# A conformer, neighbourhood-attention and expert block: q and k projected by token rows, attention's element-wise work shared out differently

**Profile.** The page is one execution under the profiler, slowest core; times in us unless marked ns, Lnnn a source line. Parts: engine busy times, 40 slices in busy tenths (PEclk is TensorE's granted clock), DMA queues, the critical chain, the costliest instruction groups (busy, mean ns, idle before and its releaser), DMA issues.

```text
span 1921.2 us, 31618 instructions
## 1 busy us (share of the span) xinstructions
PE 1820.5 (95%) x8283; PEld 1266.2 (66%) x8284; DVE 1197.3 (62%) x1889; ACT 712.3 (37%) x1223; POOL 339.5 (18%) x348
## 2 busy tenths in 40 slices
PE   6999977898999999998999999999999999999998
PEld 5787754586778845543666666666666666666665
DVE  4479997677432224644657778566676676688664
ACT  5113226611511112201435455434344444365442
POOL 0000000000000010110223333232333332333232
PEclk9999989999999999999999999999999999999999
DMA  5201101011131131412677889867686787789972
GB/s 183 78 11 44 49 28 39 7 33 50 33 135 46 33 148 66 184 47 97 233 222 251 289 301 353 274 194 255 204 299 220 257 277 262 255 294 357 319 240 32
DMA packets 105382, 321.84 MB, mean 168 GB/s; under 512 B 15472, under 2 KB 56560, under 8 KB 80368
## 3 DMA queue, kind: packets, MB, share of 16 engines
q1 hardware_dynamic: 75056, 241.89, 33.3%
q0 software_dynamic: 27968, 70.84, 15.6%
q10 hardware_dynamic: 2304, 8.39, 1.1%
HBM read 295.88 MB, written 56.62 MB: 183 GB/s over the span
## 4 chain that ended last, share of the span: by engine, by line
PE 88%; DVE 5%; ACT 4%; issue 2%; DMA 1%; SPq 0%; ACTq 0%; DVEq 0%
PE ps L388 27%; PE ps L405 17%; PE ps L933 13%; PE ps L962 6%; PE ps L851 5%; PE ps L878 5%; PE ps L375 5%; DVE conv_u L557 3%; PE ps L951 3%; ACT probs L498 2%; PE ps L1025 1%; PE ps L395 1%; PE ps L365 1%; ACT probsT L506 1%; DMA o_raw<-w_conv_out 1%
## 5 line engine op out<-in xcount | busy, mean ns | idle before, releaser
L405 PE MATMUL ps<-main,rest 128*128 x736 | 335.8, 599 | 14.6 <-issue 14.3
L388 PE MATMUL ps<-w_hi,x_hi 128*128 (+1 forms) x752 | 304.2, 405 | 7.1 <-issue 6.8
L433 DVE TENSOR_TENSOR w_lo<-main,w_hi (+1 forms) x256 | 296.0, 1217 | 4.8 <-ACT w_hi L427 4.8
L388 PE MATMUL ps<-w_hi,x_lo 128*128 (+1 forms) x752 | 295.7, 393 | 0.0
L388 PE MATMUL ps<-w_lo,x_hi 128*128 (+1 forms) x752 | 294.7, 392 | 0.0
L427 ACT ACTIVATE w_hi<-main (+1 forms) x256 | 256.6, 1059 | 12.9 <-SPq L293 12.3
L405 PEld LDWEIGHTS ps<-main,rest 128*128 128x128 f32 x736 | 132.4, 190 | 157.3 <-issue 156.9
L817 POOL DMA_INDIRECT out<-rest x92 | 157.5, 1712 | 383.8 <-DVE rest L1457 272.4
L665 DVE SCALAR_TENSOR_TENSOR rest<-rest,ps 128x256 f32<-128x256 f32 x93 | 61.9, 666 | 178.0 <-ACT rest L537 178.0
L655 DVE TENSOR_TENSOR x_lo<-ps,x_hi 128x512 fp32r<-128x512 f32 x188 | 121.0, 685 | 78.4 <-ACT x_hi L513 78.4
L311 POOL DMA_INDIRECT rest<-h_rows,rest x96 | 101.6, 1058 | 377.6 <-issue 257.9
(11 more groups left out here) (213 smaller groups left out, 2675.1 us busy)
## 6 DMA issues: line engine op xcount, KB each, us to landing
main<-w_gate SPq DMA_DIRECT2D x64, 1024.0 KB, 5.2
main<-w_up SPq DMA_DIRECT2D x64, 1024.0 KB, 7.8
main<-w_down SPq DMA_DIRECT2D x64, 1024.0 KB, 10.0
g_raw<-w_in SPq DMA_DIRECT2D x16, 512.0 KB, 3.8
x_first<-x SPq DMA_DIRECT2D x8, 512.0 KB, 7.8
ag_raw<-w_in SPq DMA_DIRECT2D x8, 512.0 KB, 7.2
qk_raw<-w_in SPq DMA_DIRECT2D x8, 512.0 KB, 3.6
wo_sb<-w_o SPq DMA_DIRECT2D x1, 4096.0 KB, 13.5
```

Source lines behind the costliest of these rows:

```text
L388: mm = pe.matmul(ps[2 + par][:, :], xp[:, cols], gu_cols(wp, e, k), start=(k == 0 and i == 0), stop=(k == KD - 1 and i == 2))
L405: mm = pe.matmul(ps[4 + n][:, :], hsT2[par][:, P * k:P * k + P], dn_cols(e, k, n), start=(k == 0), stop=(k == KF - 1))
L433: dve.tensor_tensor(w_lo[:, bass.ds((e % 2) * GU + j * PIECE, PIECE)], raw_gu[:, bass.ds((e % NGU) * GU + j * PIECE, PIECE)], w_hi[:, bass ...
```

**Timings so far.**

| what | us |
|---|---|
| time before, median of 3 (lowest, highest) | 1920.94 (1914.4, 1922.49) |
| the profiled execution: its time, its span | 1923.03, 1921.2 |
| 0.0 to 120.4: norm, transposes, conv inputs | 120.4, TensorE busy 102.31 |
| 120.4 to 227.5: q and k | 107.1, TensorE busy 107.10 |
| 227.5 to 271.5: v | 44.0, TensorE busy 39.50 |
| 271.5 to 281.0: into the attention | 9.5, TensorE busy 4.16 |
| 281.0 to 381.0: attention | 100.0, TensorE busy 82.38, VectorE 68.96, ScalarE 66.02, GpSimd 2.42 |
| 381.0 to 673.5: 32 gate and output steps | 292.5, TensorE busy 281.06 |
| 673.5 to 1921.0: w_o, router, experts | 1247.5, TensorE busy 1203.98 |

**Task.**

```python
def rms_norm(x, g):
    y = x * lax.rsqrt(jnp.mean(x * x, axis=-1, keepdims=True) + EPS)
    return y * g
...
def neighbourhood_attention(q, k, v, rpb):       # tokens are 16 rows x 64 columns
    ...
        sc = jnp.einsum('bqhd,biqjhd->bhqij', q_r, k_win) * scale   # keys of an 8 x 16 window
        sc = sc + bias[None]
        p = jax.nn.softmax(sc.reshape(b, N_HEADS, GRID_W, win_h * WIN_W), axis=-1)
        return jnp.einsum('bhqij,biqjhd->bqhd', p, v_win)
...
    h = rms_norm(x, norm_mix_g)
    proj = h @ w_in
    a, glu_gate, q, k, v, g_a, g_b = jnp.split(proj, SPLITS, axis=-1)
    y_conv = conformer_conv(a, glu_gate, conv_dw_w, conv_dw_b, conv_ln_g, conv_ln_b, w_conv_out)  # 31 taps
    q = rms_norm(q.reshape(heads), q_norm_g)     # per head, 64 wide
    k = rms_norm(k.reshape(heads), k_norm_g)
    y_attn = neighbourhood_attention(q, k, v, rpb) @ w_attn_out
    merged = sigmoid(g_a) * y_conv + sigmoid(g_b) * y_attn
    x = x + merged @ w_o
    x = x + moe_ffn(rms_norm(x, norm_ffn_g), ...)   # 64 experts, 8 per token
```

**Change tried.**

- The order of the projections is v, k, q. k and q are computed by token rows (128 tokens x 512 channels); the squares are summed by VectorE along the free axis, the root and the reciprocal are taken of 128x8 values, and four TensorE transposes and a scaling ScalarE copy turn each tile to channel-major. Each of the three weights is loaded whole.
- The taps are spread as 25, 28, 31 and 9 over the conv inputs, v, k and q, and the attention (before: 27, then 16 in q and k and 32 in v, and 9), and LN_STEP goes from 10 to 7.
- In the attention GpSimd scales the probabilities, and ScalarE and VectorE each copy one of the two transposed tiles; the values of a unit wait for both.
- The load of w_o (4,096 KB) moves from behind gate weights 8 to behind gate weights 11 on the same queue.
- ScalarE runs one Sqrt before its first input arrives.

```diff
...
-        LN_STEP = 10
+        LN_STEP = 7
...
+        def qk_tmps(i):
+
+            tmp = (k_tmp, q_tmp)[i // NT]
+            return tmp[i % 2], tmp[2 + i % 2]
...
                 if u >= 1:
-                    pe.wait_ge(s["pT_ev"], 2 * u + hh - 1)
...
             if u >= 2:
                 pe.wait_ge(s["o_ev"], u - 1)
-            for hh in range(2):
-                pe.wait_ge(s["pT_ev"], 2 * u + hh + 1)
-                for i in range(n):
+            pe.wait_ge(s["pT_evA"], u + 1)
+            pe.wait_ge(s["pT_evD"], u + 1)
+            for i in range(n):
+                for hh in range(2):
                     c0 = P * a + HD * hh
                     mm = pe.matmul(ps[6 + u % 2][HD * hh:HD * hh + HD, 0:P], v_rows[:, first + i, c0:c0 + HD],
                                    probsT[(2 * u + hh) % 4][:, P * i:P * i + P], start=(i == 0), stop=(i == n - 1))
...
+        def k_split_hi(act, j):
+            act.wait_ge(s["kw_in"], 16)
+            act.activation(K_PIECES[j][0], wk_raw[:, K_PIECES[j][1]:K_ENDS[j]], ACT.Copy).then_inc(s["k_w_hi"], 1)
+
+        def k_split_lo(dve, j):
+            at, end = K_PIECES[j][1], K_ENDS[j]
+            dve.wait_ge(s["k_w_hi"], j + 1)
+            dve.tensor_tensor(wk_lo[:, at:end], wk_raw[:, at:end], K_PIECES[j][0], ALU.subtract).then_inc(s["k_w_lo"], 1)
...
-            for hh in range(2):
-                act.wait_ge(s["pT_done"], 2 * u + hh + 1)
-                act.activation(probsT[(2 * u + hh) % 4][:, 0:P * n], ps[4 + hh][:, 0:P * n], ACT.Copy).then_inc(s["pT_ev"], 1)
+            act.wait_ge(s["pT_done"], 2 * u + 1)
+            act.activation(probsT[2 * u % 4][:, 0:P * n], ps[4][:, 0:P * n], ACT.Copy).then_inc(s["pT_evA"], 1)
...
+        def copy_pT_dve(dve, u):
+            n = keys_of(u % BANDS)[1]
+            if u >= 2:
+                dve.wait_ge(s["o_done"], u - 1)
+            dve.wait_ge(s["pT_done"], 2 * u + 2)
+            dve.tensor_copy(probsT[(2 * u + 1) % 4][:, 0:P * n], ps[5][:, 0:P * n]).then_inc(s["pT_evD"], 1)
...
-        def normalise(dve, u):
-            n = keys_of(u % BANDS)[1]
+        def row_inverse(dve, u):
             c = 2 * u % 8
             dve.wait_ge(s["p_ready"], 2 * u + 2)
             dve.reciprocal(st[:, 96 + c:98 + c], st[:, 88 + c:90 + c]).then_inc(s["rowinv_ready"], 1)
-            dve.wait_ge(s["rowinv_ready"], u + 1)
+
+        def normalise(pool, u):
+            n = keys_of(u % BANDS)[1]
+            c = 2 * u % 8
+            pool.wait_ge(s["rowinv_ready"], u + 1)
             for hh in range(2):
                 pr = probs[(2 * u + hh) % 6][:, 0:P * n]
-                dve.tensor_scalar(pr, pr, st[:, 96 + c + hh:97 + c + hh], None, ALU.mult).then_inc(s["pn_ready"], 1)
+                pool.tensor_scalar(pr, pr, st[:, 96 + c + hh:97 + c + hh], None, ALU.mult).then_inc(s["pn_ready"], 1)
...
             sp.wait_ge(s["h_ready"], NT)
             sp.dma_start(halves(wv_raw, KD), w_in_k[:, :, V0:V0 + D_ATTN]).then_inc(s["vw_in"], 16)
             load_ag(sp, 2)
             load_ag(sp, 3)
-            for c in range(2, 2 * PAIRS):
-                load_qk(sp, c)
+            sp.wait_ge(s["ag_done"], 2 * NC)
+            sp.dma_start(halves(wk_raw, KD), w_in_k[:, :, K0:K0 + D_ATTN]).then_inc(s["kw_in"], 16)
             sp.wait_ge(s["v_done"], NT)
+            sp.dma_start(halves(wq_raw, KD), w_in_k[:, :, Q0:Q0 + D_ATTN]).then_inc(s["qw_in"], 16)
+            sp.wait_ge(s["qk_ev"], 2 * NT)
             load_gate(sp, 0)
             load_gate_out(sp, 0)
             load_gate(sp, 1)
             sp.wait_ge(s["s_biased"], 2 * BANDS * (PAIRS - 1))
             load_gate_out(sp, 1)
-            for c in range(2, KD + 1):
+            for c in range(2, 2 * KD - 4):
                 load_gates(sp, c)
-
-            sp.wait_ge(s["m_done"], 2 * KD)
             sp.dma_start(wo_sb, w_o.rearrange("(k p) n -> p k n", p=P)).then_inc(s["wo_in"], 16)
-
             sp.dma_start(gate_row[:, :], ffn_g.partition_broadcast(P)).then_inc(s["row_in"], 16)
-            for c in range(KD + 1, 2 * KD):
+            for c in range(2 * KD - 4, 2 * KD):
                 load_gates(sp, c)
             sp.wait_ge(s["merged_ready"], 2 * KD)
...
+            def load_bias(a):
                 pool.dma_start(mid_sb[a % 2].rearrange("p h k -> p (h k)"), bias_mid[:, 2 * MID * a:2 * MID * (a + 1)]).then_inc(s[f"bias_in{a % 2}"], 16)
                 pool.dma_start(edge_sb[a % 2].rearrange("p h e k -> p (h e k)"), bias_edge[:, 1024 * a:1024 * (a + 1)]).then_inc(s[f"bias_in{a % 2}"], 16)
+
+            pool.wait_ge(s["qk_ev"], NT)
+            load_bias(0)
+            load_bias(1)
+            for u in range(UNITS):
+                normalise(pool, u)
+                if u in (BANDS + 1, 2 * BANDS + 1):
+                    a = u // BANDS + 1
+                    pool.wait_ge(s["s_biased"], 2 * BANDS * (a - 1))
+                    load_bias(a)
...
-            def q_or_k(i):
-                c, n = divmod(i, 2)
-                pe.wait_ge(s["qk_w_lo"], c + 1)
+            def k_or_q(i):
+                if i == 0:
+                    pe.wait_ge(s["k_w_lo"], 5)
                 if i == 2:
                     pe.wait_ge(s["u_ready"], 2 * NC)
+                if i == NT:
+                    pe.wait_ge(s["q_w_lo"], 4)
                 if i >= 4:
                     pe.wait_ge(s["qn_ready"], i - 3)
-                hi, lo = halves(qk_hi[c % 2], KD), halves(qk_lo[c % 2], KD)
+                t = i % NT
                 for k in range(KD):
-                    for j, (wp, xp) in enumerate(((hi, hT_hi), (hi, hT_lo), (lo, hT_hi))):
-                        mm = pe.matmul(qk_bank(i), wp[:, k, :], xp[:, k, 512 * n:512 * n + 512],
-                                       start=(k == 0 and j == 0), stop=(k == KD - 1 and j == 2))
+                    cols = slice(512 * k, 512 * k + 512)
+                    hi, lo = (wk_hi(k), wk_lo[:, cols]) if i < NT else (wq_hi[:, cols], wq_lo[:, cols])
+                    for j, (xp, wp) in enumerate(((hT_hi, hi), (hT_hi, lo), (hT_lo, hi))):
+                        mm = pe.matmul(qk_bank(i), xp[:, k, P * t:P * t + P], wp, start=(k == 0 and j == 0), stop=(k == KD - 1 and j == 2))
                 mm.then_inc(s["qk_done"], 1)
...
-            def square_sums(i):
-                pe.wait_ge(s["sq_ready"], i + 1)
+            def turn_qk(i):
+                pe.wait_ge(s["qn_ready"], i + 1)
+                if i == 0:
+                    pe.wait_ge(s["v_ev"], NT)
                 if i >= 2:
-                    pe.wait_ge(s["qrms_ready"], i - 1)
-                pe.matmul(ps[2 + i % 2][:, :], head_ones, sq_t[i % 2], start=True, stop=True).then_inc(s["ss_done"], 1)
...
+                for a in range(PAIRS):
+                    mm = pe.transpose(ps[2 + i % 2][:, P * a:P * a + P], qk_tmps(i)[1][:, P * a:P * a + P], ident)
+                mm.then_inc(s["qk_T"], 1)
...
+            pe.wait_ge(s["v_w_lo"], 4)
+            for t in range(NT):
+                value_rows(t)
+            for i in range(2 * NT):
+                k_or_q(i)
                 if i >= 1:
-                    square_sums(i - 1)
-            pe.wait_ge(s["v_w_lo"], 4)
-            value_rows(0)
-            square_sums(4 * PAIRS - 1)
-            for t in range(1, NT):
-                value_rows(t)
-
-            pe.wait_ge(s["qn_ready"], 4 * PAIRS)
-            pe.wait_ge(s["v_ev"], NT)
+                    turn_qk(i - 1)
+            pe.wait_ge(s["qk_ev"], NT + 2)
             score(pe, 0)
+            turn_qk(2 * NT - 1)
+            pe.wait_ge(s["qk_ev"], 2 * NT)
             score(pe, 1)
...
+            act.wait_ge(s["warm_ready"], 1)
+            act.activation(st[:, 151:152], st[:, 150:151], ACT.Sqrt).then_inc(s["warm_ready"], 1)
...
+                if it in (4, 5, 6):
+                    v_split_hi(act, it - 4)
+
+            v_split_hi(act, 3)
+            for t in range(NT):
+                act.wait_ge(s["v_done"], t + 1)
+                act.activation(v_rows[:, t, :], ps[2 + t % 2][:, :], ACT.Copy).then_inc(s["v_ev"], 1)
+                if 1 <= t <= 5:
+                    k_split_hi(act, t - 1)
+
+            for i in range(2 * NT + 1):
+                if i < 2 * NT:
                     act.wait_ge(s["qk_done"], i + 1)
                     if i >= 2:
-                        act.wait_ge(s["ss_done"], i - 1)
-                    act.activation(sq_t[i % 2], qk_bank(i), ACT.Square).then_inc(s["sq_ready"], 1)
+                        act.wait_ge(s["ss_ready"], i - 1)
+                    act.activation(qk_tmps(i)[0], qk_bank(i), ACT.Square).then_inc(s["sq_ready"], 1)
+                    act.wait_ge(s["ss_ready"], i + 1)
+                    if i >= 2:
+                        act.wait_ge(s["qrstd_ready"], i - 1)
+                    act.activation(st[:, 40 + 8 * (i % 2):48 + 8 * (i % 2)], st[:, 24 + 8 * (i % 2):32 + 8 * (i % 2)], ACT.Sqrt,
+                                   bias=eps, scale=1.0 / HD).then_inc(s["qrms_ready"], 1)
```

(161 more changed lines are left out.)

**Effect.** Run time stayed within half a per cent, down by 0.26%.

| | before | changed |
|---|---|---|
| median us (lowest to highest, 12 runs each) | 1921.67 (1914.4 to 1924.54) | 1915.72 (1913.9 to 1919.6) |
| ratio, 95% interval | | 0.9974 [0.9964, 0.9985] |
| the profiled execution's span | 1921.2 | 1914.2 |

A forecast was written before the change was run, and what follows sets the result against it. The prediction took TensorE to bound the kernel, busy without a gap in q and k and 82.4 of 100.0 us in the attention. Terms: -6.8 +3.3 -2 -10 +2.6 -0.5 = -13.4, so 1907.5 us, range 1893 to 1922.

The forecast's parts named there:

- the attention: Attention loop: one of ScalarE's two copies leaves it, 3.05 us between exponentials becomes about 2.65; 10 us less.
- strongest rival: Attention: GpSimd's scaling at its cast's pace, 2.8 us a unit, becomes the loop; 106 us, kernel 1924; no separate chance given.
- q and k: q and k projections: 16 square-sum matmul pairs of 0.86 us give way to four transposes of 0.44 each; 6.8 us less.
- The start of v: Start of v: TensorE waits for a sigmoid, the split of the last weight quarter and its subtraction; about 3.3 us more.
- The root that ScalarE takes ahead of its first input: Kernel start: the early root saves about 0.5 us.
- The way into the attention: Into the attention: the 8.2 us tap wait shrinks, the last q tile's norm, transpose and copy stand bare; 2 us less.
- The gate and output steps: Gates: the 3.7 us output-weight wait goes, the 6.7 us LN_STEP wait becomes about 13; 2.6 us more.

**Why the change gave less than half of what was predicted.**

The forecast was 13.4 us less, at 1907.5, with a range of 1893 to 1922. The time lies in the range, 5.95 us under the kernel before by the medians (1915.72 and 1921.67). The direction held, the size did not. By the traces one term, the attention, came out 12.8 us worse than forecast. That the total still lies in the range is in part luck: the other terms came out 3.5 us better together, and the part in which no code was changed was 2.9 us shorter.

**The main cause: GpSimd's scaling took back what the shared copies gave.** The forecast had the attention shrink by 10 us, because one of two copies of 0.47 us leaves ScalarE and the loop through bias, exponentials, copy, high part and low part gets shorter, from 3.05 to about 2.65 us a unit. That mechanism is real. With the copies shared and the scaling left on VectorE such a unit took 2.68 us, the kernel 1903.64 us, and the stretch from the last projection matmul to the first gate matmul 107.1 us, against 116.1 with the whole attention put back: 9 us. The step that failed is that the move of the scaling to GpSimd stood in the sum at nothing, as if it were hidden. On GpSimd a tile of 384 columns takes 1242 ns instead of 417, two in a row 2.46 us; the transposes of each head wait for that head's tile and the values for both. Those 2.46 us stand in the chain of waits, TensorE waits 19.6 us for them, and the stretch is back at 117.0 us. With the scaling cut to 8 columns (320 ns) the stretch was 102.7 us; with one tile on GpSimd and one on VectorE it was 106.4 and the kernel took 1905.16. VectorE was not slowed by sharing the work: its bias operation on a tile of 384 took 552 ns with the scaling on GpSimd and 551 before.

The forecast had the price in hand: it named as its strongest rival that GpSimd runs at the pace of its cast, 1893 ns for 512 elements, and worked out 1.4 us a tile, 106 us of attention and 1924 us for the kernel. The tile took 1.24 us. So the rival's mechanism was the one that happened. Its total was 8 us high: it had the attention grow by 6 us from 100, where it grew by 2.8 (104.4 to 107.2 us, from the first transpose of probabilities to the first gate matmul), and the rest is the 3.5 and 2.9 us named above. The only row that the forecast had for GpSimd over several hundred elements belonged in the sum and not beside it.

The Trainium skill, GPSIMD Engine Reference, section "Key points", says that for elementwise work VectorE is about twice as fast, and its section "Engine selection" that a one-input operation runs roughly at line rate on GpSimd. By this case's rows the ratio for this one-input scaling is 1242 to 417, or 3.0; the measurement decides.

**q and k, forecast 6.8 us less: right.** The matmuls for the square sums of 0.86 us a tile were replaced by four transposes of 0.44, 16 x 0.42 = 6.7. The three projections together took 137.7 us instead of 145.3; up to their last matmul only 15 of the 16 sets of transposes have run, so 16 x 0.86 - 15 x 0.44 = 7.2 of the 7.6 us are this.

**The start of v, forecast 3.3 us more: right.** TensorE waits 2.9 us for the last quarter of the weights: a sigmoid of 0.60, a rounding of 0.95 and a subtraction of 1.24 in a row. The root that ScalarE takes ahead of its first input was put at 0.5 us less; the stage of the conv inputs ended 0.7 earlier. In the kernel before ScalarE loads a table of 1.28 us twice, at 4.12 and at 6.58 us; now one such load stands at 0.71, before the input is there.

**The way into the attention, forecast 2 us less: right.** From the last projection matmul to the first transpose of probabilities it is 9.7 us instead of 11.9. TensorE's wait of 8.2 us behind VectorE's queued taps is gone; in its place it waits 2.4 us for the norm of the last q tile, 0.8 for the copy of its transposes and 1.9 for GpSimd's first scalings.

**The gate and output steps, forecast 2.6 us more: nearly right.** The wait at the layer norm went from 6.7 to 12.6 us, where 13 was forecast; the 3.7 us wait for output weights that were queued behind w_o is gone. The waits add up to 2.2 us more, but TensorE's busy time fell from 281.1 to 279.6, and the 32 steps take 0.8 us more. The larger wait in the chain of waits of the changed kernel: before the layer norm come the sigmoid, a split of the next weights and seven taps, and TensorE stands still through all of it.

```profile
434.63 0.60 ACT slot_mem L1201
435.22 0.95 ACT g_hi L507
436.20 1.23 DVE g_lo L512
437.43 0.60 DVE o_lo L514
438.03 1.21 DVE conv_u L587
...
445.86 1.30 DVE conv_u L587
447.20 9.79 PE ps L956 x16
```

**What the gain consists of.** With the old attention put back into the changed kernel it took 1915.66 us, the same as with the whole change. So the gain is that of the projections and the way out of them, less the waits at v and at the layer norm. What is left open is a few us of the attention's length: the attention part alone, put into the kernel before, cost 2.6 us by the medians (ratio 1.0011 [0.9998, 1.0025]), while its trace shows the stretch 6.3 us longer and the part behind the gates 2.8 shorter. That stretch had a lower granted clock, 0.83 instead of 0.91, of which the last section has more; no run tells how much of the 6.3 us it is.

**What to carry to other kernels.**

Before an operation is moved to an idle engine, price it there and ask what waits for it. GpSimd was busy in 22% of the whole run and 76.7 of the 117.0 us here, so it never ran out of time, and yet it was the longest link between two others: work handed over unit by unit counts by its latency and not only by its share. Two moves in one loop need to be timed one at a time: here one gave 9 us and the other took them back, and only their sum, nothing, showed in the time. If an idle engine is three times slower, give it the part that fits into the wait the loop has anyway; one of two tiles there cost nothing measurable (1905.16 us, against 1903.64 with both on VectorE).

**What the runs showed of the hardware.**

**GpSimd's scaling costs by the column.** 128x8 took 320 ns, 128x384 took 1242 ns: 922 / 376 = 2.5 ns a column. On VectorE, in the kernel before, the same operation took 350 ns at 256 columns and 417 at 384, 0.5 ns a column.

**It gets slower beside VectorE's scaling.** Where VectorE scaled the other tile at the same moment, GpSimd's tile of 384 took 1467 ns and not 1242, while VectorE's took 421 and not 417. The timeline of the kernel with one tile on each (start us, us) and its group over the attention:

```profile
303.78 0.42 DVE L616 TENSOR_SCALAR probs<-probs,st 128x384 f32<-128x384 f32 x1
...
303.84 1.47 POOL L623 TENSOR_SCALAR probs<-probs,st 128x384 f32<-128x384 f32 x1 [2.01 <-DVE st L613]
```

```profile
L623 POOL TENSOR_SCALAR probs<-probs,st 128x384 f32<-128x384 f32 x24 | 35.2, 1467 | 41.6 <-DVE st L613 41.5
```

The Trainium skill, SBUF — State Buffer, section "Who interferes with whom", says that VectorE and GpSimd share a pair of memory ports and that a VectorE scaling in its fast mode and a GpSimd operation exclude each other, whoever is first going on. The trace agrees in kind: VectorE starts 0.06 us ahead and keeps its time, GpSimd takes 0.23 longer.

**Beside a tap one of the two was sometimes longer.** In the changed kernel GpSimd's first tile of 256 columns, begun 0.19 us after a VectorE tap of 1.26 us, took 1.88 us, and the next such tile 0.91; the kernel before with the attention part alone shows the same. With one tile on each engine the first tile began 0.20 us before the tap and took 1.08, and the tap took 1.50. But at 307.93 us in the changed kernel a tap began 0.54 us into a scaling, and both kept their times, 1.27 and 1.24 us. No run tests which of this the overlap causes. The changed kernel's first tile:

```profile
267.99 1.88 POOL L621 TENSOR_SCALAR probs<-probs,st 128x256 f32<-128x256 f32 x1 [44.27 <-DVE st L613]
```

**Value matmuls that alternate between the heads take less time.** With one head's six after the other's, 12 take 1.15 us; with the heads in turn, 0.88. First the kernel with the attention put back, then the changed one, both at full granted clock:

```profile
282.65 1.15 PE L365 MATMUL ps<-probsT,v_rows 128*64 128x128 f32 x12
```

```profile
306.49 0.88 PE L366 MATMUL ps<-probsT,v_rows 128*64 128x128 f32 x12
```

This order came with the change; what it is worth in the kernel's time was not measured by itself.

**Behind some waits TensorE is granted the lower clock, and then its matmuls are what is slow.** In two stretches of the changed kernel (columns: stretch, length, then busy us and instructions of PE, PEld, DVE, ACT and POOL, granted clock, DMA share, GB/s):

```profile
304.00:310.00 6.00, 5.33 (x46) 3.03 (x46) 4.15 (x12) 2.96 (x11) 4.42 (x4) 1.00 0.00 0
...
328.00:337.00 9.00, 7.83 (x42) 5.19 (x44) 3.85 (x14) 4.53 (x16) 6.20 (x6) 0.53 0.13 51
```

At 1.00, full speed or 2.4 GHz, 46 matmul instructions take 5.33 us; at 0.53, close to half speed or 1.2 GHz, 42 of the same kinds take 7.83. In the chain of waits the 12 value matmuls of a unit take 0.83 us at 306.56 and 1.48 at 330.97. The first slow ones are the four score instructions at 326.07, 1.47 us instead of 0.92; just ahead of them TensorE had waited for GpSimd for 1.31 and 0.68 us:

```profile
325.01 0.55 PE L353 MATMUL ps<-cst,probs 128*128 128x128 f32 x3 [0.68 <-POOL probs L621]
...
326.07 1.47 PE L343 MATMUL ps<-kT,qT 64*128 64x384 f32 x4
```

The same two waits stand at 297.61 and 298.83, and 298.8 to 302.2 ran at 0.53 as well; behind the waits of 0.96 and 0.67 at 311.63 and 312.85 the clock stayed at 1.00 (311 to 316). So a wait alone does not tell whether the clock falls, and no run was made on it.

The kernel with the old attention put back has such stretches too: it enters the attention at 0.50 (271.2 to 275.0), where the kernel before had 1.00 in the 4 us from 281, and has 0.66 from 327 to 340. Both run the same attention code. From the second set of transposes to the first gate matmul it took 104.3 us with 85.9 busy, the kernel before 101.0 with 82.4. The distances between VectorE's reciprocals follow the same pattern in both (3.05, 4.25, 2.79, 2.71, 2.98 and 4.03 us at first) but for four: 4.68 and 3.79 at the start against 3.05 twice, 3.31 at 300 us against 3.06, and 4.46 at 331 us against 3.66. These four make up 3.4 us, and in their order the clock was 0.50 (271.2 to 275.0), 0.83 (276.4 to 280.2), 0.58 (298.0 to 302.1) and 0.51 (331.3 to 335.8). So what the shorter way into the attention gained was lost again to slower matmuls.
